# Loading the first adaLN weight units in pairs of neighbours, and running them in the order 0 1, 4 5, 2 3, 6 7

## The edit

Two neighbouring units become one transfer of 2 MB, whose rows in memory are 512 fp32 values (2 KB) in place of 256 (1 KB). The units now come in the order 0 1, 4 5, 2 3, 6 7, in place of 0 4, 1 5, 2 6, 3 7. Since the first pair holds no scale, the first modulation moves behind the sums of the second pair, and the third moves behind the products and sums of the last pair.

```diff
-    out = [("ada", i) for p in range(4) for i in (p, p + 4)]
+    out = [("ada", i) for i in (0, 1, 4, 5, 2, 3, 6, 7)]
...
     yield from both(product, 1)
+    yield from both(sums, 1)
     yield ("modulate", 0, 0)
-    yield from both(sums, 1)
     yield from both(product, 2)
     yield ("modulate", 0, 2)
     yield from both(sums, 2)
     yield ("mm", k_tile, 0)
-    yield ("modulate", 0, 4)
     yield from both(product, 3)
     yield from both(sums, 3)
+    yield ("modulate", 0, 4)
     yield ("mm", k_tile, 1)
     yield ("modulate", 0, 6)
     yield ("mm", k_tile, 2)
...
-                for u in range(FRONT):
-                    at = UNITS[u][1] * UC
-                    sp.dma_start(ada[u][:].rearrange("p (k c) -> p k c", c=UC),
-                                 w_ada[:, at:at + UC].rearrange("(k p) c -> p k c", p=P)).then_inc(s_ada[u], 16)
-                    if u == 1:
+                for n in range(FRONT // 2):
+                    at = UNITS[2 * n][1] * UC
+                    sp.dma_start(ada[n][:], w_ada[:, at:at + 2 * UC].rearrange("(k p) c -> p k c", p=P)).then_inc(s_ada[n], 16)
+                    if n == 0:
                         load(RING[0])
...
-                        pe.wait_ge(s_ada[x.u], 16)
+                        pe.wait_ge(s_ada[x.u // 2], 16)
...
+                        part_ = ada[x.u // 2][:, k, x.u % 2 * UC:(x.u % 2 + 1) * UC] if x.u < FRONT else w[:, k * UC:(k + 1) * UC]
+                        mm = pe.matmul(ada_banks(x)[0][rows, :], cT[:, k, :], part_, start=(k < 4), stop=(k >= 4))
```

More of the change, by code:

```diff
@@ L444, in program @@
             ("xn", [P, TT + 1, DM]), ("cn", [NSEQ, DM]), ("cgate", [NSEQ, DM]), ("vrow", [NVEC, P]),
-            *[(f"ada{i}", [P, UW]) for i in range(FRONT)])
+            *[(f"ada{i}", [P, KT, 2 * UC]) for i in range(FRONT // 2)])
         (xhat0,) = stage(("xhat0", [P, KT, TOK]))
@@ L492, in program @@
         s_pe_front, s_act_front, s_dve_front = sem("s_pe_front"), sem("s_act_front"), sem("s_dve_front")
-        s_ada = [sem(f"s_ada{i}") for i in range(FRONT)]
+        s_ada = [sem(f"s_ada{i}") for i in range(FRONT // 2)]
         s_mid = sem("s_mid")
@@ L787, in tile_part @@
                 if x.kind == "ada":
-                    w = ada[x.u] if x.u < FRONT else late[LATE.index(x.u)] if x.u in LATE else mid
+                    w = late[LATE.index(x.u)] if x.u in LATE else mid
                     for k in range(KT):
                         rows = slice(k % 4 * CG, (k % 4 + 1) * CG)
-                        mm = pe.matmul(ada_banks(x)[0][rows, :], cT[:, k, :], w[:, k * UC:(k + 1) * UC], start=(k < 4), stop=(k >= 4))
+                        part_ = ada[x.u // 2][:, k, x.u % 2 * UC:(x.u % 2 + 1) * UC] if x.u < FRONT else w[:, k * UC:(k + 1) * UC]
+                        mm = pe.matmul(ada_banks(x)[0][rows, :], cT[:, k, :], part_, start=(k < 4), stop=(k >= 4))
                     mm.then_inc(s_mm, 1)
```

## The computation

```python
def layer(x, c, prm, lb, s0, w_buf, buf_k=None, buf_v=None):
    ...
    mod = (jax.nn.silu(c) @ w_ada + b_ada)[:, None, :]      # w_ada: 1024 x 6144
    sh_a, sc_a, g_a, sh_m, sc_m, g_m = jnp.split(mod, N_MOD, axis=-1)
    h = rms_norm(x, norm_mix) * (1.0 + sc_a) + sh_a
    z = h @ w_in
    q, k, v, rq, rf, ri, rg, ga, gr = jnp.split(
        z, np.cumsum(IN_SIZES)[:-1].tolist(), axis=-1)
    ...
    x = x + g_a * (mixed @ w_out)
    h2 = rms_norm(x, norm_mlp) * (1.0 + sc_m) + sh_m
    x = x + g_m * (jnp.square(jax.nn.relu(h2 @ w_up)) @ w_down)
```

## Where the time went without the edit

| | before |
|---|---|
| median of three runs | 1152.51 us |
| the profiled execution's own time | 1152.23 us |
| its span | 1150.4 us |
| TensorE matmul busy | 1099.8 us (96%) |
| VectorE busy | 682.5 us (59%) |
| ScalarE busy | 487.3 us (42%) |
| GpSimd busy | 88.1 us (8%) |
| DMA, mean over the span | 104 GB/s |
| DMA, first three of 40 slices | 307, 270, 296 GB/s |

### Profiler output for the unedited kernel

One profiled execution on the slowest core, in us unless ns is written; L12 is line 12 of the kernel. 1 busy time (PEld: TensorE's weight loads), 2 busy tenths in 40 slices (PEclk: granted clock), 3 DMA queues, 4 the chain that ended last, 5 costly groups with the idle time before them and its releaser, 6 DMA issues.

```text
span 1150.4 us, 21500 instructions
## 1 busy us (share of the span) xinstructions
PE 1099.8 (96%) x8725; PEld 1041.6 (91%) x8725; DVE 682.5 (59%) x1512; ACT 487.3 (42%) x851; POOL 88.1 (8%) x65
## 2 busy tenths in 40 slices
PE   5899999998999999999999998899999999999997
PEld 4698889976999999999899998899999999999997
DVE  5736554444487877778875545637355563636465
ACT  3543556456544454643444224542323323242334
POOL 2400000000000000000000011420101001010101
PEclk9899999999999999999999999999999999999998
DMA  9884333212321313222222481222232223223202
GB/s 307 270 296 155 116 106 109 77 38 74 119 93 56 113 58 113 77 76 69 81 83 88 152 255 42 65 83 74 74 110 74 74 75 109 74 74 97 73 16 83
DMA packets 108775, 120.20 MB, mean 104 GB/s; under 512 B 2692, under 2 KB 98780, under 8 KB 108389
## 3 DMA queue, kind: packets, MB, share of 16 engines
q1 hardware_dynamic: 108677, 118.83, 32.2%
HBM read 108.99 MB, written 11.80 MB: 105 GB/s over the span
## 4 chain that ended last, share of the span: by engine, by line
PE 79%; DVE 11%; ACT 5%; issue 3%; DMA 1%; POOL 0%; SPq 0%; DVEq 0%; ACTq 0%; POOLq 0%
PE PS L847 59%; PE PS L802 4%; PE PS L956 2%; DVE wR L1403 2%; PE PS L820 2%; ACT wR L1086 1%; PE PS L793 1%; DVE xhat L1371 1%; PE PS L926 1%; PE PS L904 1%; PE PS L890 1%; ACT pr L1213 1%; DMA xn<-in_x_sample 1%; PE PS L769 1%; PE PS L996 1%
## 5 line engine op out<-in xcount | busy, mean ns | idle before, releaser
L847 PE MATMUL PS<-hR,wR 128*128 128x288 f32 x3744 | 523.5, 298 | 0.8 <-issue 0.8
L847 PEld LDWEIGHTS PS<-hR,wR 128*128 128x128 f32 x3744 | 502.7, 188 | 9.7 <-issue 8.8
L1403 DVE TENSOR_TENSOR wR<-raw,wR 128x512 fp32r<-128x512 f32 x260 | 203.1, 781 | 107.7 <-ACT wR L1086 100.2
L847 PE MATMUL PS<-actR,wR 128*128 128x288 f32 (+2 forms) x1920 | 260.9, 297 | 1.8 <-DVE actR L1545 1.8
L847 PEld LDWEIGHTS PS<-actR,wR 128*128 128x128 f32 x1920 | 257.0, 189 | 3.0 <-DVE actR L1545 2.0
L1086 ACT ACTIVATE wR<-raw 128x512 fp32r<-128x512 f32 x260 | 164.4, 632 | 140.6 <-PE PS L847 132.9
L1465 DVE CAST actR<-tmp 128x576 fp32r<-128x576 f32 x32 | 15.2, 476 | 125.8 <-ACT tmp L1197 125.8
L802 PE MATMUL PS<-wR,hR 128*128 128x256 f32 x600 | 77.5, 286 | 0.0
L802 PEld LDWEIGHTS PS<-wR,hR 128*128 128x128 f32 x600 | 73.4, 191 | 1.8 <-issue 1.7
L1420 DVE SCALAR_TENSOR_TENSOR xT<-PS,mods,xT 128x288 f32<-128x288 f32 x68 | 35.2, 518 | 62.8 <-PE PS L847 56.2
L1196 ACT ACTIVATE tmp<-PS 128x576 f32<-128x576 f32 x32 | 20.9, 652 | 120.0 <-PE PS L847 117.7
(11 more groups left out here) (219 smaller groups left out, 1066.1 us busy)
## 6 DMA issues: line engine op xcount, KB each, us to landing
raw<-in_w_in SPq DMA_DIRECT2D x30, 1024.0 KB, 5.2
raw<-in_w_up SPq DMA_DIRECT2D x16, 1024.0 KB, 5.4
raw<-in_w_down SPq DMA_DIRECT2D x16, 1024.0 KB, 5.1
mid<-in_w_ada SPq DMA_DIRECT2D x12, 1024.0 KB, 5.2
ada<-in_w_ada SPq DMA_DIRECT2D x8, 1024.0 KB, 12.0
S<-in_state_hgrn SPq DMA_DIRECT2D x8, 512.0 KB, 4.4
out_hgrn_sample<-S SPq DMA_DIRECT2D x8, 512.0 KB, 6.7
raw<-in_w_out SPq DMA_DIRECT2D x4, 1024.0 KB, 5.6
```

The lines of the kernel that those rows point to most:

```text
L847: mm = pe.matmul(PS[:, 2 * x.pair + h, 0:size], weights(x, w, k, col), rhs[r], start=(k == 0 and n == 0), stop=(k == last and n == 2))
L1403: done(dve.tensor_tensor(w[:, 1, cols], raw[SLOT[SPLITS[n]]][:, cols], w[:, 0, cols].bitcast(F32), ALU.subtract), s_lo)
```

## A guess before measuring

It took VectorE's chain of waits in the first 60 us as the bound: v weights split at 58.4 us against v matmuls at 58.93, gaining 0.5 us of 1152.51, so 1152.0 us, range 1147.5 to 1155.5.

## Timing with the edit

Change in run time: +0.26%.

Over 20 runs each the kernel takes 1152.76 us with the change (1150.04 to 1156.12) and 1149.58 us without it (1147.18 to 1153.88). The ratio is 1.0026 with a 95% interval of 1.0016 to 1.0037: slower by 3.0 us (1.8 to 4.3), worked out as the ratio times 1149.58.

What follows compares the result with a forecast made beforehand.

Steps and rivals of the forecast that it cites:

- A gain of 0.5 us: Start of the v matmuls: 58.4 us, set by the v weights' split, against 58.93 before; under 0.1% of 1152.51.
- the loads have slack: Front loads: last unit lands about 39.8 us, its products run at 42.33; longer rows shorten only a hidden 1 us wait.
- the first modulation starts about 1 us later: VectorE, front: the first modulation stands behind the second pair's sums, about 1 us later, half of it won back.
- the fourth modulation: VectorE, front: starts near 50.7 us, not 48.04, 2.6 later; the v weights' split follows it.
- the start of the third modulation: VectorE, front: at 46.0 us in place of 41.42, after the last pair's products, copies and sums; takes 4.7 us.
- the k chunk at 4.95 us: TensorE, front: first k chunk keeps its earlier length, 37.45 + 4.95, and ends near 42.9 us.
- about 3 were forecast: Front, last pair's products to third modulation: products 1.93 us, then copies and sums about 1 us, an estimate.
- The 1.7 us that TensorE was to gain at the second k chunk: TensorE, front: second k chunk starts near 46.0 us in place of 47.73.
- the 58.4 forecast: VectorE, front: split of the v weights done at 58.4 us, 55.8 before; the v matmuls wait for it.
- The way to a slower end: Front: modulations run into GpSimd's and ScalarE's work, v weights some 7 us late, giving 1159 us; chance of slower 0.06.
- The bar: Start of the v matmuls before the change, 58.93 us, against which the forecast split at 58.4 was set.

## Review

### Why the prediction had the wrong direction

**The main cause.** The kernel became slower by 3.0 us (ratio 1.0026, 1.0016 to 1.0037) because the new order puts two pieces of TensorE's work on the chain of waits ahead of the third modulation (the scaling and shifting of the third pair of channel tiles): the first k chunk, 24 matmuls on the first two tiles, and the products of the last pair of weight units. The chunk, and the small sums ahead of it, run at half clock (granted clock 0.50 from 34 to 42 us). The third modulation starts 15.9 to 16.2 us after the first, 10.6 before. With the new order alone and 1 KB rows the kernel was as slow (1.0033, 1.0021 to 1.0045). With the last four units back in the old order it came to 1.0010 (1.0001 to 1.0019), though its k chunk was as slow (5.99 us). With the change left as it is and 6 unread matmuls in TensorE's idle stretches the clock held at 2.4 GHz, the k chunk took 3.43 us in place of 5.64, and the loss was gone (0.9991, 0.9978 to 1.0005). So the loss needs both, the order and the lower clock. With the clock held the third modulation still starts 13.2 us after the first; those 2.6 us over before are the order's own, and go into slack that the v matmuls had. In the kernel before, the same chunk is slow as well (4.95 and 5.60 us) but off the chain: VectorE is busy with the third modulation meanwhile, and TensorE waits for it afterwards (0.96 to 2.39 us).

**Forecast and outcome.** A gain of 0.5 us and a time within 0.5% were forecast. The change of 0.26% is within that band, but on the other side of zero, and clear of noise. That the forecast time, 1152.0 us, lies so near the 1152.76 measured is luck: it started from 1152.51, the median of three runs, where twenty give 1149.58, and those 2.9 us happen to make up for the loss that was not foreseen.

**What was right.** That the loads have slack and longer rows bring nothing: the order alone costs as much as order and pairs together, within intervals of 1.2 to 1.4 us either way. That the first modulation starts about 1 us later: from the input's landing to its scale operation it is 19.0 us in both traces of the change and 18.0 in both of before. That the fourth modulation, and behind it VectorE's split of the v weights into high and low parts, become what the v matmuls wait for: they wait 0.86 us for it in both traces.

**The step that failed** is the start of the third modulation, put at 46.0 us. It was measured at 46.98, in a trace whose input landed 1.02 us earlier than in the trace forecast from, so at 48.0 like for like, that is, counted from the input's landing. The missing 2 us are TensorE's lower clock to the greater part. The prediction took the k chunk at 4.95 us and left the small sums ahead of it at their length of before; in the change the sums took 1.88 us (1.07 at full clock) and the chunk 5.64, 1.5 us more together. From the last products to the scale operation it took 3.5 us (43.47 to 46.98) where about 3 were forecast. The granted clock of this stretch had no place in the sum, though it was 0.50 in the trace of before as well. The 1.7 us that TensorE was to gain at the second k chunk went the same way: forecast at 46.0, it started at 46.52, or 47.5 like for like, against 47.58 before.

**The steps behind it.** The fourth modulation's scale operation, 0.18 us long before, took 1.28 in the change, since it now begins (51.08 us) while GpSimd still makes the low parts of the third modulation (49.0 to 52.3 us). The third modulation itself was shorter than forecast (4.1 us, not 4.7). Together, 2.0 + 1.1 - 0.6, the v weights were split 2.5 us later than the 58.4 forecast: at 59.94, or 60.96 like for like. So the split came 2 us behind the 58.93 at which the v matmuls began before, where the forecast had it 0.5 us ahead. The way to a slower end that the prediction named, modulations running into GpSimd's work, did happen, but it was worth 1.1 us and not 7.

**The bar was too high.** The start of the v matmuls at 58.93 us was taken as fixed, 3.1 us behind the split of their weights. In that trace a second stretch at half clock lay inside the k matmuls (72 of them in 11.35 us). In a second trace of the same kernel it was absent (9.83 us), and the v matmuls began 44.5 us after the input in place of 46.0. The one trace forecast from was of a run of 1152.23 us, 2.65 over the median of 20. Half of its apparent slack was this.

**What stays open.** Whether the kernel before would gain from the same unread matmuls was not tried; so the order's price when both kernels run at full clock is not known. Nor was the first half of the new order tried alone, the likely rest of 0.1% in the kernel with its second half in the old order. The fronts of that kernel and of the one with 6 unread matmuls are equally long in their one trace each (45.3 and 45.2 us from the input to the v matmuls), yet their times are 1.0010 and 0.9991 of before: why the second is some 2 us faster over the whole kernel is not shown.

### What to carry to other kernels

Bigger transfers are worth their price only if the order that they force is free: see which engine's work the new order puts on the chain, and price it with the clock granted at that place, not with the mean over the span. An instruction that is slow but off the chain (here a k chunk at half clock) is a debt that a reordering can call in. Compare stages by distances within one trace, from an event that both kernels share, and take two traces of the kernel before, since one may carry a random stretch that looks like slack.

### What the runs showed of the hardware

- TensorE's clock fell to half in the front after stretches with little matmul work, and stayed at 1.00 through the front where those stretches were filled. In the change TensorE was busy for 0.56 us of the 2 us from 30 to 32, and the clock stood at 0.50 from 34 to 42 us; with 6 unread matmuls it was 1.00 throughout. The Trainium skill, "TensorE: Matmul & The Clock Gate", section "Part 1: The HAM clock gate", says that the throttled state is the default and activity releases it; on activity the traces agree (k chunk 5.64 us without the unread matmuls, 3.43 with them).
- A VectorE operation on 18 elements per partition took 0.18 us alone and 1.28 us when it started during a GpSimd operation (1.4 to 1.8 us each); it ended at 52.36 us, as GpSimd did at 52.33. The Trainium skill, "SBUF — State Buffer", section "Who interferes with whom", says that a VectorE instruction with two SBUF inputs contends with a GpSimd instruction that reads SBUF, and that the ports they share are an exclusive lock; this fits.
- Rows of 2 KB did move faster than rows of 1 KB: 385 against 348 GB/s over 20 to 32 us, in the change and before. With the order alone, and so 1 KB rows, it was 348 again. The Trainium skill, "DMA: Bandwidth & Descriptors", section "Specifications", gives 512 B as enough for line rate and about 358 GB/s as one core's limit from HBM; here rows of 2 KB brought 11% over rows of 1 KB, and 8% over that limit.
- The same loads of the input landed between 11.2 and 13.6 us in eight traces: 12.8 and 11.3 for the kernel before, 11.8 and 13.6 for the change.
